# Small VectorE operations of the attention in another form, the state products moved ahead of it, and the second modulation's transposes one group later

## The chip, the cores and the metric

One core of a Trainium2 chip runs the whole program. The metric is the device time of one execution in microseconds (us); several executions are timed and their median is taken. Lower is better.

The engines of the core are TensorE (PE for its matmuls, PEld for its weight loads), VectorE (DVE), ScalarE (ACT), GpSimd (POOL) and SyncE (SP, which only starts transfers here). They run side by side, each through its own list of instructions in order, and wait for one another on counting semaphores.

## The reference

Two layers over 256 tokens of width 1024, all in float32. Each layer is

```python
mod = silu(c) @ ada_w[l] + ada_b[l]          # six vectors of 1024: the modulation
h = rmsnorm(x) * (1 + sc1) + sh1
proj = h @ w_in[l]                           # 1024 x 8208
out_a = conv_module(proj)                    # depthwise conv, layernorm over channels, silu
out_b = ssd(proj)                            # state space part: 16 heads, 2 chunks of 128 tokens
out_c = attention(proj)                      # 8 heads of 64, causal softmax over 256 tokens
x = x + g1 * ((g_a * out_a + g_b * out_b + g_c * out_c) @ mix_out[l])
h = rmsnorm(x) * (1 + sc2) + sh2
x = x + g2 * (swiglu(h) if l == 0 else top2_of_8_experts(h))
```

and one more RMSNorm stands at the end. The state space part needs, before its heads can start, the products `xdt = x * dt` (one factor per token and head) and `xdt * decay` for the first chunk, from which the state that the second chunk inherits is computed.

## The kernel before

Activations are kept transposed, channels in the 128 partitions and the 256 tokens along the free dimension. Weights stream in chunks of 1 MB: SyncE fills a ring of six slots, and each slot is filled again once a semaphore says that TensorE is through with it.

**The combined projection.** Each layer has 32 chunks (`w_chunk`, its matmuls are line 690; called `w_next(n)` from chunk 2 on). A chunk is 32 matmuls of 128x128 by 128x256. ScalarE copies the result out of PSUM (line 1339). TensorE computes chunks 20 to 31 in a loop over `i` from 0 to 11, and puts the attention and the state space part between them.

**The attention.** Heads go in four pairs. After chunk `20 + i`, for `i` from 1 to 4, TensorE does `probs_transpose` of pair `i - 1` (line 706), then `scores` of pair `i` (lines 700 and 701, not for `i = 4`), then `pv` of pair `i - 1` (lines 715 and 717). While TensorE computes a chunk, VectorE has one pair to do: for both heads `head_scores` (line 1616 adds the causal mask to the scores in PSUM, 1619 and 1620 take the maxima of the two query blocks, 1621 turns their signs), ScalarE takes the exponentials with their sums (1404 and 1405), and for both heads `head_probs` (1626 inverts the sums, 1627 and 1628 scale the two query blocks, 128 and 256 wide). VectorE ends the pair with a copy of the result of `pv` (1757), and only then begins the scores of the next pair.

**The state products.** Inside the first pair's turn (`if i == 1`) VectorE also computes `xdt`, two TENSOR_TENSOR of 1024 elements (line 1748), and `xdtd`, one more (line 1753). TensorE needs them only for line 881, after chunk 24. Ahead of the attention VectorE has the cumulated decays (1725, 1726), then waits for a sum of TensorE (line 844) and does the conv module's variance, inverse deviation and scaling (1728, 1730, 1731), then the mask on the state space part's scores (1736).

**The modulation.** The vectors `mod` are computed by GpSimd: for each of 24 column blocks per layer it multiplies a 1 MB weight block by `c` (line 609, 128x2048) and folds it in three additions to 128x256 (line 615: 128x1024, 128x512, 128x256), then starts the transfer of a later block (593). It does layer 0's blocks partly beside the attention of layer 0, and all of layer 1's beside layer 0's feed-forward. TensorE turns two blocks at a time (`ada_transpose(l, q)`, line 680, which waits for GpSimd's semaphore `apool_s`), and VectorE sums them (`ada_reduce`, line 1570).

**The feed-forward of layer 0.** Eleven groups of 256 hidden channels. In group `g` TensorE computes gate and up for two tiles (`gate_up`, line 762), then the down product of group `g - 1` (`down`, line 773), then `ada_transpose(1, g)`. VectorE multiplies gate by up (line 1815) and runs `ada_reduce(1, T // 2 - 1)` behind the tile pairs. In group 0 there is no down product. The last transposes and sums come after the last down product, while ScalarE copies the result out.

Where a semaphore is needed inside VectorE's own list, `then_wait` signals and waits at once.

Of the kernel before, what the change touches and what calls it, by code (L numbers as in the profile page):

```python
# [17 lines left out]
P = 128  # L18
D_MODEL, SEQ, DEPTH = 1024, 256, 2
KT = D_MODEL // P  # L20
TT = SEQ // P
# [72 lines left out]
def trunk(nc, x_cols, c_cols, par_cols, ada_units, dense_units, moe_units, out):  # L94
# [7 lines left out]
    with ctx:  # L102
# [520 lines left out]
        def _(pe):  # L623
# [154 lines left out]
            for l in range(DEPTH):  # L778
# [150 lines left out]
                if l == 0:  # L929

                    for g in range(GD):
                        gs, gn = slot_of(("g", 0, g))
                        us, un = slot_of(("u", 0, g))
                        pe.wait_ge(full[gs], gn)
                        pe.wait_ge(full[us], un)
                        for j in range(2):
                            pe.wait_ge(hm_s, 2 * g + j + 1)
                            gate_up(gs, us, j, hT, SEQ, g == 0 and j == 0)
                        if g:
                            dsl, dn = slot_of(("d", 0, g - 1))  # L940
                            pe.wait_ge(full[dsl], dn)
                            pe.wait_ge(hm_s, HM0 + 2 * g)
                            down(dsl, (g - 1) % 2, SEQ, g == 1, False)

                        ada_transpose(1, g)
                    dsl, dn = slot_of(("d", 0, GD - 1))
                    pe.wait_ge(full[dsl], dn)
                    pe.wait_ge(hm_s, HM0 + 2 * GD)
                    down(dsl, (GD - 1) % 2, SEQ, False, True)
                    ada_transpose(1, ADA_CHUNKS // 2 - 1)  # L950

                    pe.wait_ge(ye_s, 1)
                    pe.wait_ge(ared_s, ADA_CHUNKS - ADA_FIRST // 2)
                    for m in range(KT):
                        pe.wait_ge(cf_s, m + 1)
                        for t in range(TT):
                            last = nc.tensor.transpose(ps[:, 6 + m % 2, t * P:(t + 1) * P],
                                                       ysb[:, t, m * P:(m + 1) * P], ident[:, :])
                        last.then_inc(c_s, 1)
# [576 lines left out]
        def _(dve):  # L1536
# [74 lines left out]
            def head_scores(l, h):  # L1611
                b, n = h % 2, HEADS_A * l + h
                dve.wait_ge(sc_s, n + 1)
                if n >= 2:
                    dve.wait_ge(ptr_s, n - 1)
                v.scalar_tensor_tensor(sc[:, b, :], ps[:, 3 + b, 0:384], DH ** -0.5, amask[:, :],
                                       ALU.mult, ALU.add).then_inc(msk_s, 1)
                dve.wait_ge(msk_s, n + 1)
                v.reduce_max(smx[:, b, 0, 0:1], sc[:, b, 0:P], AX.X)
                then_wait(v.reduce_max(smx[:, b, 0, 1:2], sc[:, b, P:384], AX.X))  # L1620
                v.tensor_scalar(smx[:, b, 1, :], smx[:, b, 0, :], -1.0, None, ALU.mult).then_inc(mx_s, 1)

            def head_probs(l, h):
                b, n = h % 2, HEADS_A * l + h
                dve.wait_ge(ex_s, n + 1)
                then_wait(v.reciprocal(smx[:, b, 3, :], smx[:, b, 2, :]))
                v.tensor_scalar(sc[:, b, 0:P], sc[:, b, 0:P], smx[:, b, 3, 0:1], None, ALU.mult)
                v.tensor_scalar(sc[:, b, P:384], sc[:, b, P:384], smx[:, b, 3, 1:2], None, ALU.mult).then_inc(pr_s, 1)

            def seg_of(l, k):  # L1630

# [35 lines left out]
            for l in range(DEPTH):  # L1667
# [56 lines left out]
                dve.wait_ge(ac_s, l + 1)  # L1724
                then_wait(v.tensor_copy(acum[:, :, :], ps[:, 2, 336:368].rearrange("p (a b) -> p a b", a=2)))
                v.tensor_tensor(dec[:, 0, :], ps[:, 2, 368:384], acum[:, 0, :], ALU.subtract).then_inc(acs_s, 1)
                dve.wait_ge(cvar_s, l + 1)
                v.tensor_scalar(rs[:, 0, :], ps[:, 2, 0:SEQ], 1.0 / CONF_WIDTH, EPS, ALU.mult, ALU.add).then_inc(cvr_s, 1)
                dve.wait_ge(csd_s, l + 1)
# [10 lines left out]
                for i in range(1, 5):  # L1740
                    for h in (2 * i - 2, 2 * i - 1):
                        head_scores(l, h)
                    for h in (2 * i - 2, 2 * i - 1):
                        head_probs(l, h)
                    if i == 1:

                        for t in range(TT):
                            last = v.tensor_tensor(xdt[:, t, :].rearrange("p (h d) -> p h d", d=DH),
                                                   xs_tm[:, t, :].rearrange("p (h d) -> p h d", d=DH),
                                                   dts[:, 3, t, :].unsqueeze(2).broadcast_to([P, HEADS_S, DH]), ALU.mult)  # L1750
                        then_wait(last)
                        dve.wait_ge(dcy_s, l + 1)
                        v.tensor_tensor(xdtd.rearrange("p (h d) -> p h d", d=DH),
                                        xdt[:, 0, :].rearrange("p (h d) -> p h d", d=DH),
                                        dec[:, 1, :].unsqueeze(2).broadcast_to([P, HEADS_S, DH]), ALU.mult).then_inc(xd_s, 1)
                    dve.wait_ge(pv_s, HEADS_A * l + 2 * i)
                    v.tensor_copy(ao[:, i - 1, :], ps[:, 7, (i - 1) % 2 * SEQ:(i - 1) % 2 * SEQ + SEQ]).then_inc(ao_s, 1)
                for k in range(8):
# [51 lines left out]
                if l == 0:  # L1810
                    for T in range(2 * GD):
# [3 lines left out]
                        v.tensor_tensor(hm[:, g % 2, T % 2, :], sil[:, T % 2, :], ps[:, T % 2, SEQ:2 * SEQ],  # L1815
                                        ALU.mult).then_inc(hm_s, 1)

                        if T % 2 == 0 and T:
                            ada_reduce(1, T // 2 - 1, modn)
                    for q in range(GD - 1, ADA_CHUNKS // 2):  # L1820
                        ada_reduce(1, q, modn)
                    for m in range(KT):
                        dve.wait_ge(c_s, m + 1)
# [345 lines left out]
```

## Time and profile before

| | |
|---|---|
| timed runs | 1979.03 us median of 3 (1977.25 to 1979.48) |
| the profiled execution's own time | 1974.96 us |
| its span, first to last instruction | 1973.2 us |
| TensorE busy | 1829.3 us, 93% of the span |
| TensorE's mean granted clock | 0.967 of full |
| VectorE, ScalarE, GpSimd busy | 25%, 14%, 18% |
| HBM traffic | 533.93 MB, mean 271 GB/s |

Times inside the kernel are counted from the start of the span. Layer 0's projection and mixers run from about 32 to 404 us, its feed-forward from 412 to 654, layer 1's projection and mixers from 667 to 1019, the experts from about 1054 to 1955. A busy share counts an engine as busy while one of its instructions has started and not ended, so an instruction that stands waiting for something inside the chip counts as busy too. TensorE's granted clock is 1.00 at full speed (2.4 GHz) and 0.5 at the lower level (1.2 GHz); a stretch between these is a mixture.

### The profile page before, as it was taken

The numbers are of one execution on the slowest core, as the hardware profiler recorded it, in microseconds if no ns is written. First come the engines' busy times: TensorE is split into PE (matmuls) and PEld (weight loads), VectorE is DVE, ScalarE is ACT, GpSimd is POOL, SyncE is SP. The second block draws the span as 40 slices with busy tenths as digits, with TensorE's granted clock in tenths as the row PEclk, the third lists the DMA queues.
The fourth block names the chain that finished last, engine by engine and source line by source line (L and its number), as shares of the span: only waits on it lengthen the run. The fifth ranks groups of instructions, "written<-read, shape, count | busy, mean of one in ns | idle before, by whom it ended". The sixth has DMA issues, their size and how long they took to land.

```text
span 1973.2 us, 28343 instructions
## 1 busy us (share of the span) xinstructions
PE 1829.3 (93%) x11311; PEld 1296.3 (66%) x11312; DVE 490.6 (25%) x1079; ACT 279.4 (14%) x527; POOL 351.4 (18%) x215
## 2 busy tenths in 40 slices
PE   7999799989999899999988799998899969989886
PEld 5888588877777688888866387864344425555443
DVE  1794734110000276233323100001000010001002
ACT  2104212010000210523012000010000100010002
POOL 2609910059997000000000000000000000000000
PEclk9999899989999999999989799998899998999999
DMA  9645543156774444333556995579998899999995
GB/s 394 255 153 210 188 139 122 64 215 255 276 274 155 169 149 149 128 107 107 184 204 279 421 420 232 210 275 421 421 421 320 333 421 420 420 415 421 422 422 234
DMA packets 73851, 533.93 MB, mean 271 GB/s; under 512 B 8320, under 2 KB 8320, under 8 KB 8960
## 3 DMA queue, kind: packets, MB, share of 16 engines
q1 hardware_dynamic: 67680, 489.72, 62.9%
q0 software_dynamic: 5760, 41.95, 5.8%
q8 instruction: 94, 1.54, 0.3%
q10 hardware_dynamic: 288, 0.50, 0.1%
q14 instruction: 29, 0.24, 0.0%
HBM read 531.08 MB, written 1.05 MB: 270 GB/s over the span
## 4 chain that ended last, share of the span: by engine, by line
PE 76%; DMA 8%; SPq 7%; DVE 3%; ACT 2%; issue 2%; POOL 1%; ACTq 0%; DVEq 0%
PE ps L690 21%; PE ps L1068 11%; PE ps L753 8%; SPq L518 7%; PE ps L762 7%; PE ps L1212 6%; PE ps L1106 5%; DMA xc<-in_moe_units 4%; PE ps L773 4%; PE ps L1232 3%; PE ps L1144 2%; DMA sq<-in_moe_units 2%; DMA ring<-in_moe_units 1%; DMA misc<-in_ada_units 1%; PE ps L1175 1%
## 5 line engine op out<-in xcount | busy, mean ns | idle before, releaser
L690 PE MATMUL ps<-hT,ring 128*128 128x256 f32 x2048 | 455.5, 383 | 5.0 <-ACT hT L1334 5.0
L690 PEld LDWEIGHTS ps<-hT,ring 128*128 128x128 f32 x2048 | 390.7, 192 | 62.2 <-issue 8.3
L609 POOL TENSOR_TENSOR aring<-aring,ccol 128x2048 f32<-128x2048 f32 x40 | 145.4, 3634 | 234.4 <-ACT hT L1334 160.7
L762 PE MATMUL ps<-hT,ring 128*128 128x256 f32 x704 | 158.9, 388 | 4.0 <-ACT hT L1334 4.0
L762 PEld LDWEIGHTS ps<-hT,ring 128*128 128x128 f32 x704 | 136.6, 195 | 23.5 <-issue 4.4
L615 POOL TENSOR_TENSOR aring<-aring 128x1024 f32<-128x1024 f32 x80 | 148.6, 1858 | 6.3
L1068 PE MATMUL ps<-ring,hT 128*64 128x256 f32 (+2 forms) x1144 | 132.3, 362 | 5.9 <-DMA ring<-in_moe_units 5.9
L2001 DVE TENSOR_TENSOR proj<-proj,ps 128x256 f32<-128x256 f32 (+2 forms) x28 | 14.6, 521 | 412.3 <-PE ps L1068 412.3
L1068 PEld LDWEIGHTS ps<-ring,hT 128*64 128x64 f32 (+2 forms) x1144 | 74.8, 132 | 58.6 <-issue 34.3
L1702 DVE SCALAR_TENSOR_TENSOR misc<-cpad,par,misc 128x256 f32<-128x256 f32 x240 | 102.6, 502 | 0.0
L1339 ACT ACTIVATE proj<-ps 128x512 f32<-128x512 f32 x64 | 38.2, 596 | 328.9 <-PE ps L690 328.9
L753 PE MATMUL ps<-proj,ring 128*128 128x256 f32 x384 | 83.4, 379 | 0.0
L753 PEld LDWEIGHTS ps<-proj,ring 128*128 128x128 f32 x384 | 72.8, 190 | 9.9
L773 PE MATMUL ps<-ring,proj 128*128 128x512 f32 x176 | 77.3, 592 | 0.0
L1465 ACT ACTIVATE proj<-ps 128x256 f32<-128x256 f32 (+2 forms) x28 | 13.0, 464 | 366.7 <-PE ps L1068 366.7
L1815 DVE TENSOR_TENSOR proj<-proj,ps 128x256 f32<-128x256 f32 x22 | 9.3, 421 | 212.0 <-ACT proj L1437 212.0
L1212 PE MATMUL ps<-hT,ring 128*128 128x160 f32 x416 | 60.1, 300 | 1.3 <-DMA ring<-in_moe_units 1.3
L1212 PEld LDWEIGHTS ps<-hT,ring 128*128 128x128 f32 x416 | 57.5, 190 | 2.4 <-DMA ring<-in_moe_units 1.6
L753 PE MATMUL ps<-hT,ring 128*128 128x256 f32 x256 | 55.8, 380 | 3.0 <-DVE hT L1779 3.0
L773 PEld LDWEIGHTS ps<-ring,proj 128*128 128x128 f32 x176 | 33.4, 190 | 37.3 <-issue 36.8
L1144 PE MATMUL ps<-ring,hT 128*32 128x256 f32 x624 | 44.6, 420 | 12.0 <-DMA ring<-in_moe_units 11.4
L753 PEld LDWEIGHTS ps<-hT,ring 128*128 128x128 f32 x256 | 48.5, 190 | 10.3 <-DVE hT L1779 3.8
(358 smaller groups left out, 1993.3 us busy)
## 6 DMA issues: line engine op xcount, KB each, us to landing
ring<-in_moe_units SPq DMA_DIRECT2D x144, 1024.0 KB, 21.2
ring<-in_dense_units SPq DMA_DIRECT2D x121, 1024.0 KB, 4.9
aring<-in_moe_units SPq DMA_DIRECT2D x48, 1024.0 KB, 20.1
proj<-in_moe_units SPq DMA_DIRECT2D x48, 1024.0 KB, 20.1
aring<-in_ada_units POOLq DMA_DIRECT2D x40, 1024.0 KB, 6.2
extra<-in_moe_units SPq DMA_DIRECT2D x24, 1024.0 KB, 20.9
xc<-in_moe_units SPq DMA_DIRECT2D x24, 1024.0 KB, 21.7
misc<-in_moe_units SPq DMA_DIRECT2D x24, 1024.0 KB, 22.0
```

Source lines behind the costliest of these rows:

```text
L518: sp.dma_start(eslot[u % EXP_SLOTS], moe_units[ds(expert, 1), u].rearrange("e p n -> p (e n)")).then_inc(efull[u % EXP_SLOTS], 16)
L609: last = g.tensor_tensor(w, w, ccol[:, :].unsqueeze(2).broadcast_to([P, KT, 256]), ALU.mult)
L615: last = g.tensor_tensor(dst, w[:, 0:half_k, :], w[:, half_k:2 * half_k, :], ALU.add)
L690: last = mm(ps[:, n % 2, j * SEQ:(j + 1) * SEQ], wide(s)[:, k, j * P:(j + 1) * P], hT[:, k, :], start=(k == 0), stop=(k == KT - 1))
L753: last = mm(ps[:, idx % 2, j * SEQ:(j + 1) * SEQ], view(s)[:, k, (cols + j) * P:(cols + j + 1) * P], rhs[:, k, :], start=(k == 0), stop=(k ...
L762: last = mm(ps[:, j, c0:c0 + n], wide(w)[:, k, j * P:(j + 1) * P], x_src[:, k, 0:n], start=(k == 0), stop=(k == KT - 1))
L773: last = mm(dst, hm[:, b, j, t * P:t * P + rows], rows2(slot)[:, j, hf * 512:(hf + 1) * 512], start=(first and j == 0), stop=(stop and j = ...
L1068: last = mm(ps[rows * c:rows * (c + 1), bank, 4 * t0:4 * (t0 + rows)], xg[:, 4 * h + k, t0:t0 + rows], w[:, k, 4 * rows * c:4 * rows * (c ...
L1106: last = mm(dst, hmt[:, g % 2, h0:h0 + rows], w[:, i, cols], start=(g == 0 and j == 0), stop=(g == GE - 1 and j == 3))
L1144: last = mm(ps[r0:r0 + n, bank, 0:SEQ], xg[:, 4 * h + k, 0:n], w[:, k, SEQ * c:SEQ * (c + 1)], start=(h == 0 and k < 2), stop=(h == 1 and ...
L1212: last = mm(ps[:, j % 2, c0:c0 + n], w[:, k, j * P:(j + 1) * P], xg[:, 4 * h + k, 0:n], start=(h == 0 and k == 0), stop=(h == 1 and k == 3))
L1702: v.scalar_tensor_tensor(cacc[:, m, :], cpad[:, m, ds(k, SEQ)], cwcol[:, l, ds(k * CT + m, 1)], cacc[:, m, :], ALU.mult, ALU.add).then_inc ...
```

## The change

Three edits.

1. In `head_scores` and `head_probs` three VectorE instructions that read one tensor (TENSOR_SCALAR, lines 1621, 1627, 1628) become SCALAR_TENSOR_TENSOR, which reads the same tensor a second time: `x * -2 + x` in place of `x * -1`, and `min(x * s, x)` in place of `x * s` (`s` is at most 1 and `x` is not negative).
2. The three state products leave the first pair's turn and go ahead of the conv module's variance on VectorE's list, behind the cumulated decays, with a wait for ScalarE's copies of the first four of the transposed tiles that they read.
3. In layer 0's feed-forward `ada_transpose(1, q)` comes after group `q + 1` instead of group `q`, with the last two after the last down product, and VectorE's `ada_reduce` moves with it.

```diff
-                        ada_transpose(1, g)
+                        if g:
+                            ada_transpose(1, g - 1)
 ...
-                    ada_transpose(1, ADA_CHUNKS // 2 - 1)
+                    for q in range(GD - 1, ADA_CHUNKS // 2):
+                        ada_transpose(1, q)
 ...
-                v.tensor_scalar(smx[:, b, 1, :], smx[:, b, 0, :], -1.0, None, ALU.mult).then_inc(mx_s, 1)
+                v.scalar_tensor_tensor(smx[:, b, 1, :], smx[:, b, 0, :], -2.0, smx[:, b, 0, :],
+                                       ALU.mult, ALU.add).then_inc(mx_s, 1)
 ...
-                v.tensor_scalar(sc[:, b, 0:P], sc[:, b, 0:P], smx[:, b, 3, 0:1], None, ALU.mult)
-                v.tensor_scalar(sc[:, b, P:384], sc[:, b, P:384], smx[:, b, 3, 1:2], None, ALU.mult).then_inc(pr_s, 1)
+                v.scalar_tensor_tensor(sc[:, b, 0:P], sc[:, b, 0:P], smx[:, b, 3, 0:1], sc[:, b, 0:P], ALU.mult, ALU.min)
+                v.scalar_tensor_tensor(sc[:, b, P:384], sc[:, b, P:384], smx[:, b, 3, 1:2], sc[:, b, P:384],
+                                       ALU.mult, ALU.min).then_inc(pr_s, 1)
 ...
                 v.tensor_tensor(dec[:, 0, :], ps[:, 2, 368:384], acum[:, 0, :], ALU.subtract).then_inc(acs_s, 1)
+                dve.wait_ge(xse_s, 5 * l + 4)
+                for t in range(TT):
+                    last = v.tensor_tensor(xdt[:, t, :].rearrange("p (h d) -> p h d", d=DH),
+                                           xs_tm[:, t, :].rearrange("p (h d) -> p h d", d=DH),
+                                           dts[:, 3, t, :].unsqueeze(2).broadcast_to([P, HEADS_S, DH]), ALU.mult)
+                then_wait(last)
+                dve.wait_ge(dcy_s, l + 1)
+                v.tensor_tensor(xdtd..., xdt[:, 0, :]..., dec[:, 1, :]..., ALU.mult).then_inc(xd_s, 1)
                 dve.wait_ge(cvar_s, l + 1)
 ...
-                    if i == 1:
-                        (the same five instructions)
 ...
-                        if T % 2 == 0 and T:
-                            ada_reduce(1, T // 2 - 1, modn)
-                    for q in range(GD - 1, ADA_CHUNKS // 2):
+                        if T % 2 == 0 and T > 2:
+                            ada_reduce(1, T // 2 - 2, modn)
+                    for q in range(GD - 2, ADA_CHUNKS // 2):
                         ada_reduce(1, q, modn)
```

## Rows read from the trace of the kernel before

**Rows 1.** The page, part 1: busy time, share of the span, instructions

```profile
PE 1829.3 (93%) x11311; PEld 1296.3 (66%) x11312; DVE 490.6 (25%) x1079; ACT 279.4 (14%) x527; POOL 351.4 (18%) x215
```

**Rows 2.** Waits of PE: total us, times, longest

```profile
PE ps L706 <- DVE heads L1628: 14.1, 5, 8.9
...
PE ps L680 <- POOL proj L615: 3.8, 1, 3.8
```

**Rows 3.** Chunks 21-24, both layers: length; busy PE, PEld, DVE, ACT, POOL; clock, DMA

```profile
189.20:249.54 60.34, 46.25 (x223) 35.12 (x221) 47.03 (x63) 16.07 (x47) 56.94 (x32) 0.86 0.54 201
826.32:866.74 40.42, 40.01 (x223) 32.55 (x221) 20.58 (x63) 15.72 (x47) 0.00 (x0) 1.00 0.34 121
```

**Rows 4.** Costliest VectorE groups by form: count, busy us, mean ns, idle before

```profile
L1621 DVE TENSOR_SCALAR smx<-smx 128x2 f32<-128x2 f32 x16 | 14.4, 900 | 0.6
...
L1627 DVE TENSOR_SCALAR heads<-heads,smx 128x128 f32<-128x128 f32 x16 | 14.4, 899 | 0.6
```

**Rows 5.** Timeline, layer 0: first and last VectorE instruction of pairs 1 and 2

```profile
189.31 0.56 DVE L1616 SCALAR_TENSOR_TENSOR heads<-ps,amask 128x384 f32<-128x384 f32 x1 [1.03 <-PE ps L701]
...
196.34 0.34 DVE L1628 TENSOR_SCALAR heads<-heads,smx 128x256 f32<-128x256 f32 x1
...
205.91 0.54 DVE L1616 SCALAR_TENSOR_TENSOR heads<-ps,amask 128x384 f32<-128x384 f32 x1
...
216.00 0.34 DVE L1628 TENSOR_SCALAR heads<-heads,smx 128x256 f32<-128x256 f32 x1
```

**Rows 6.** Timeline, layer 0: what VectorE does between pairs 1 and 2

```profile
196.60 5.76 DVE L1748 TENSOR_TENSOR proj<-proj,dts 128x1024 f32<-128x1024 f32 x2
202.39 3.26 DVE L1753 TENSOR_TENSOR sq<-proj,dec 128x1024 f32<-128x1024 f32 x1
205.57 0.41 DVE L1757 COPY proj<-ps 128x256 f32<-128x256 f32 x1
```

**Rows 7.** Between chunks 21/22 and chunks 22/23 of layer 0, columns as in Rows 3

```profile
196.20:198.88 2.68, 2.67 (x23) 1.60 (x21) 2.68 (x4) 1.38 (x3) 2.36 (x3) 1.00 0.58 134
214.92:220.12 5.20, 4.63 (x22) 2.71 (x22) 1.38 (x3) 0.98 (x2) 4.80 (x4) 0.52 0.31 77
```

**Rows 8.** Timeline, early layer 0: GpSimd beside the convolution's VectorE steps

```profile
76.36 3.62 POOL L609 TENSOR_TENSOR aring<-aring,ccol 128x2048 f32<-128x2048 f32 x1
```

**Rows 9.** Line 1702, 77-80.5 and 82.8-84.5 us: count, ns min/median/max, starts

```profile
L1702 DVE SCALAR_TENSOR_TENSOR misc<-cpad,par,misc x2: 2569/3462/4354, 75.9 to 80.2; 128x256 f32<-128x256 f32 x2
L1702 DVE SCALAR_TENSOR_TENSOR misc<-cpad,par,misc x2: 945/1214/1484, 82.7 to 84.1; 128x256 f32<-128x256 f32 x2
```

**Rows 10.** Prices of wide operations, whole trace: count, ns min/median/max

```profile
L1714 DVE SCALAR_TENSOR_TENSOR xc<-proj,par,xc x72: 473/478/485, 131.9 to 776.0; 128x255 f32<-128x255 f32 x24, 128x254 f32<-128x254 f32 x24, 128x253 f32<-128x253 f32 x24
L1628 DVE TENSOR_SCALAR heads<-heads,smx x16: 340/344/348, 195.4 to 859.3; 128x256 f32<-128x256 f32 x16
```

**Rows 11.** Timeline, layer 0, ahead of the attention: VectorE, GpSimd

```profile
172.62 3.69 POOL L615 TENSOR_TENSOR aring<-aring 128x1024 f32<-128x1024 f32 x2
...
179.79 0.42 DVE L1728 TENSOR_SCALAR rs<-ps 128x256 f32<-128x256 f32 x1 [8.33 <-PE ps L844]
```

**Rows 12.** Timeline, layer 1: pair 2's last VectorE instruction, TensorE's use of it

```profile
840.41 0.35 DVE L1628 TENSOR_SCALAR heads<-heads,smx 128x256 f32<-128x256 f32 x1
...
842.76 0.71 PE L706 MATMUL ps<-ident,heads 128*128 128x128 f32 x5
```

**Rows 13.** Feed-forward, group 0's end and group 1's two tiles, columns as in Rows 3

```profile
429.02:433.75 4.73, 0.90 (x4) 0.91 (x5) 0.42 (x1) 0.38 (x1) 4.25 (x5) 0.76 0.81 277
433.75:442.93 9.18, 9.18 (x33) 7.70 (x33) 0.00 (x0) 0.00 (x0) 8.63 (x6) 0.75 0.76 317
442.95:449.84 6.89, 6.89 (x34) 6.06 (x32) 1.02 (x2) 0.38 (x1) 6.73 (x3) 1.00 0.42 152
```

**Rows 14.** Timeline, feed-forward: GpSimd's last step of blocks 1 and 3

```profile
432.07 0.72 POOL L615 TENSOR_TENSOR proj<-aring 128x256 f32<-128x256 f32 x1
...
450.28 0.73 POOL L615 TENSOR_TENSOR proj<-aring 128x256 f32<-128x256 f32 x1
```

## What the change will do: the prediction

> **What bounds the kernel now.** I read the page's busy shares first, then TensorE's waits, then the busy times of short stretches, and last the timeline of VectorE and GpSimd. TensorE is busy 93% of the span [rows 1], so time can only be won where it stands idle or runs at its lower clock. Of its waits, two belong to the places that the change touches [rows 2]: line 706, the transposes of the probabilities, waits for VectorE's line 1628 for 14.1 us in all, five times, once for 8.9 us; line 680, the modulation's transposes, waits once, 3.8 us, for GpSimd.
>
> How much the attention loses is seen by setting the two layers side by side. Chunks 21 to 24 with what stands between them take 60.34 us in layer 0 and 40.42 us in layer 1 [rows 3], with the same 223 matmul records. The difference, 19.9 us, is the most that this place can give. The two rows also say where it comes from: GpSimd is busy for 56.94 us of the first stretch and for nothing of the second, VectorE is busy 47.03 us against 20.58 with the same 63 instructions, and the granted clock is 0.86 against 1.00. So VectorE is slower beside GpSimd. The costliest VectorE groups show it [rows 4]: 16 sign changes of 128x2 elements take 900 ns in the mean, 16 scalings of 128x128 take 899 ns, and 16 scalings of 128x256, twice the work, only 344 ns [rows 10]. The first two stand waiting inside the instruction; the third always rides in directly behind a scaling that has just waited.
>
> **Edit 1, the other form.** The question is whether SCALAR_TENSOR_TENSOR with two SBUF tensors escapes this wait. The trace before has that form beside a busy GpSimd, in the convolution: line 1702 reads cpad and misc, both in SBUF, costs about 470 ns when nothing is in its way (the 128x255 rows of line 1714 say 478 [rows 10]), and around 76 to 85 us four of them in a row take 4354, 2569, 1484 and 945 ns [rows 9]. The first runs out at 80.3 us, just behind GpSimd's 128x2048 product of 76.36 to 79.98 [rows 8]; less their own 0.47 us the four waited 3.9, 2.1, 1.0 and 0.5 us, a mean of 1.9, which falls in step with GpSimd's ever shorter steps. So the new form waits like the old one, and I book no wait as removed.
>
> The Trainium skill speaks against this edit too: its page "SBUF — State Buffer", section "Who interferes with whom", says that a VectorE instruction with two SBUF inputs contends with a GpSimd instruction that reads SBUF, and that whichever issues first keeps the shared port pair for its whole length while the other is blocked. By that rule the edit trades one blocked form for another. The trace agrees, with the 4.35 us row.
>
> What the form costs: the 256 wide scaling goes from 344 to 478 ns, +0.13 us [rows 10]. The 128 wide one has no row in this form; I bound it at nothing below, since at 256 the old form is the shorter, and above by not more than the wide one's +0.13; I take +0.05, since the difference goes with the width. The sign change has two elements and I take nothing. That is 0.18 us per head, 0.36 per pair, over four pairs of layer 0 a loss of 1.4 us (0.9 to 2.1). In layer 1 it is covered: pair 2's last scaling ends at 840.41 + 0.35 = 840.76 and TensorE comes for it at 842.76 [rows 12], 2.0 us later, and the pairs repeat. Without that cover it would be another 1.4.
>
> **Edit 2, the state products.** In layer 0 they hold VectorE from 196.60 to 205.57 (5.76 and 3.26 us, with waits inside them) [rows 6]. TensorE ended pair 1's `pv` when chunk 22 began, at 198.88 [rows 7], so the copy of line 1757 could have started at about 198.95. It starts at 205.57. The second pair's scores are behind it on VectorE's list, and TensorE's chunk 23 behind those. Taking the products away starts pair 2's chain 205.57 - 198.95 = 6.6 us sooner: +6.6.
>
> Where they go: VectorE is idle for 8.33 us up to 179.79 [rows 11], so from about 171.5. GpSimd runs there as well (3.69 us of line 615 from 172.62 [rows 11]), so I price them as they stood, waits and all: 171.5 + 5.76 + 3.26 = 180.5 us. That is 0.7 us past the variance's start. Queued behind them are the variance, the inverse and the scaling of the conv module, then ScalarE's silu, and behind it the exponentials of pair 1. Pair 1's first VectorE step waits for TensorE until 189.31 [rows 5], so a step that is 0.7 us late comes to nothing and I book 0. The bad end is one more wait of the longest kind, 3.9 us [rows 9], which pair 1 could not hide: 4 us. The good end is 0. The products are also three instructions that block GpSimd in their turn and so shift its phase against pair 1. In layer 1 GpSimd is silent, TensorE has no wait there, and the move is worth nothing.
>
> What is late next: the pairs themselves. A pair's chain, from the mask to the last scaling, takes 189.31 to 196.68 = 7.4 us for pair 1 and 205.91 to 216.34 = 10.4 us for pair 2 [rows 5]. A chunk takes about 7 us, so pair 1 just fits and the others don't. Which it is depends on what GpSimd is doing when each of them asks, and that lot is drawn again for all four. I take the four lots as worth the same in sum as before: 0. If all four drew pair 1's, three pairs would gain up to 3.0 and the best is about +8; if pair 1 drew pair 2's and the others fell no better, -4.
>
> The clock: after the 8.9 us stall the short matmuls between chunks 22 and 23 took 5.20 us at a granted clock of 0.52, where the same ones between 21 and 22 took 2.68 at 1.00 [rows 7]. That is 2.5 us for one long stall. The stall becomes about a third as long but stays: I book +1.0 (0 to 2.5).
>
> Layer 0's attention: 6.6 - 1.4 + 0 + 0 + 1.0 = 6.2 us won.
>
> **Edit 3, the transposes one group later.** TensorE ends group 0 at 429.02 and waits for block 1 of GpSimd, whose last step runs from 432.07 to 432.79 [rows 14]; with the transposes it loses 4.73 us until 433.75 [rows 13]. It then starts group 1 at the lower clock: the first tile takes 9.18 us at 0.75, the second 6.89 at 1.00, 2.3 us more [rows 13]. After the change TensorE goes from group 0 straight into group 1, so both go: 4.73 + 2.29 = 7.0 us. The two weight chunks of group 1 have long been asked for, since they need only slots that the mixing product gave back. At the end of group 1, at about 429 + 3 x 7 = 450 us (two tiles of 6.9 [rows 13] and a down product, which I take to be as long as a tile), block pair 0 has been ready since 432.8; GpSimd makes a pair every 18.2 us (432.07 to 450.28 [rows 14]) and TensorE then asks for one every 21, so the wait doesn't come back. The transposes that leave group 0 are done after the last down product, beside ScalarE's copy of the result, and so is VectorE's last sum; I book 0. If the clock came back no sooner than now, only 4.7 would be left.
>
> **The sum.** 6.2 + 7.0 = 13.2 us. The profiled execution took 1974.96 us (span 1973.2), which gives 1961.8 for its like; the median of the timed runs is 4.1 us higher, 1979.03, and gives 1965.8. All that follows (layer 1, the experts) starts when this work is done, so the gain passes through. The ends: 1.2 in the attention (6.6 - 1.4 - 4) and 4.7 in the feed-forward make 5.9, 1973.1; 6.6 - 0.9 + 8 + 2 = 15.7 and 7.0 make 22.7, 1956.3.
>
> **The rivals.**
>
> A, the waits go. If the three-operand form did slip past GpSimd, layer 0's pairs would run as layer 1's: 19.9 us won there [rows 3], the longer form being covered as in layer 1, and 7.0 in the feed-forward: 26.9, so 1952.1 us. For it: the form of line 1616, which reads PSUM and SBUF, shows 0.54 to 0.56 us beside GpSimd [rows 5]. Against it: the four rows of line 1702 [rows 9], which have just the operands of the new scalings.
>
> B, slower: the wide scaling loses its ride. Today none of its 16 waits (340 to 348 ns [rows 10]): it slips in behind the 128 wide one, before GpSimd asks again. In the new form the narrow one lasts longer, and each of the four in a row of line 1702 lost its turn to GpSimd [rows 9]. If all 8 wide scalings of layer 0 wait the mean 1.9 us, that is 15.2 us; the four stalls of TensorE grow by 3.8 us each and bring the lower clock with them, between 0 and the 2.5 us of [rows 7], say 1.5 each, 6.0. Then 13.2 - 15.2 - 6.0 = -8.0: 1987.0 us. It decides from 13.2 / 8 = 1.65 us per wide scaling.
>
> C, hardly any change: the attention's 6.2 is eaten by worse lots (-4) and by a late variance step (-4 more), and the feed-forward keeps 4.7: 2.9 us, 1976.1 us.
>
> **How the numbers follow.** Forecast 1965.8 with 0.73, A 0.12, B 0.07, C 0.08. A difference of 0.2%, 4.0 us, is about what a measurement of this kernel can tell from none. The forecast's own range and A lie on the faster side: 0.85. C is the same: 0.08. B is slower: 0.07. For 8 times in 10 the range must reach beyond 1956.3 to A, since B and C alone take 0.15: 1951 to 1974.5.
>
> **What would show it.** In the attention of layer 0, lines 1621 and 1627 in the new form should still show instructions of over 1 us each time GpSimd runs (right), or none over 0.6 us (A). The 256 wide form should read about 0.48 us throughout; if its mean in layer 0 is above 1.5, it is B. Pair 2's mask (line 1616) should start within 1 us of the start of chunk 22, not 7 us after. The variance of line 1728 should start at 179.8 to 180.5. Chunks 21 to 24 of layer 0 should take 54 us (45 to 59). In the feed-forward line 680 should have no wait for GpSimd, and group 1's first tile should take 6.9 us at a clock of 1.00. I am wrong if the stretches after 1054 us change their length.

## The result, and the profile after

The changed kernel takes 1981.65 us (median of 20 runs, 1978.77 to 1984.77). The kernel before, in 20 runs beside it, took 1979.26 (1975.32 to 1984.17). The ratio is 1.0013, with a 95% interval of 1.0007 to 1.0019: 2.4 us slower, within 0.2% of no change. The forecast was 1965.8.

The profiled execution of after took 1981.52 us. Its page says:

```profile
span 1979.7 us, 28343 instructions
...
PE 1838.5 (93%) x11311; PEld 1300.8 (66%) x11312; DVE 499.2 (25%) x1079; ACT 279.6 (14%) x527; POOL 350.4 (18%) x215
```

The instruction counts are those of [rows 1], but VectorE is busy 8.6 us longer and TensorE 9.2 us. Where that lies is read from short stretches of after, with the columns of [rows 3]: chunks 21 to 24 of layer 0, the same of layer 1, and group 1 of the feed-forward's tiles.

```profile
192.22:259.91 67.69, 48.25 (x223) 36.14 (x222) 50.15 (x60) 16.37 (x47) 58.89 (x35) 0.82 0.50 187
829.06:869.50 40.44, 40.03 (x223) 32.55 (x222) 18.64 (x62) 14.82 (x47) 0.00 (x0) 1.00 0.32 111
...
437.90:451.83 13.93, 13.93 (x66) 12.28 (x65) 0.84 (x2) 0.77 (x2) 13.14 (x9) 1.00 0.82 328
```

Layer 0's attention grew from 60.34 us [rows 3] to 67.69, although three long VectorE instructions had left it. Layer 1's stayed at 40.4. Group 1 of the feed-forward runs at a clock of 1.00 with no gap ahead of it: 13.93 us, where the transposes and the two tiles took 4.73 + 9.18 + 6.89 = 20.8 [rows 13], so 6.9 us are won there. TensorE's waits in after name the place of the loss:

```profile
PE ps L706 <- DVE heads L1631: 19.4, 6, 6.4
```

Line 706 waits 19.4 us in six waits, where it was 14.1 in five [rows 2]; the wait of line 680 for GpSimd is gone. In the numbering of after, line 1618 is the mask, 1623 the sign, 1630 the 128 wide scaling (the narrow one), 1631 the 256 wide one. VectorE's groups of after between 190 and 262 us (count, then busy us and mean ns):

```profile
L1630 DVE SCALAR_TENSOR_TENSOR heads<-heads,smx 128x128 f32<-128x128 f32 x8 | 18.7, 2338 | 0.3
L1631 DVE SCALAR_TENSOR_TENSOR heads<-heads,smx 128x256 f32<-128x256 f32 x8 | 12.4, 1547 | 0.0
L1623 DVE SCALAR_TENSOR_TENSOR smx<-smx 128x2 f32<-128x2 f32 x8 | 8.7, 1084 | 0.3
```

The wide scaling takes 1547 ns in the mean. None of its 16 took more than 348 before [rows 10]. Its lines between 194 and 206 us, with GpSimd beside them, show how (start, length):

```profile
194.81 3.71 POOL L615 TENSOR_TENSOR aring<-aring 128x1024 f32<-128x1024 f32 x2
...
197.30 1.37 DVE L1630 SCALAR_TENSOR_TENSOR heads<-heads,smx 128x128 f32<-128x128 f32 x1
198.59 1.01 DVE L1631 SCALAR_TENSOR_TENSOR heads<-heads,smx 128x256 f32<-128x256 f32 x1
198.60 0.72 POOL L615 TENSOR_TENSOR proj<-aring 128x256 f32<-128x256 f32 x1
...
199.62 0.59 POOL L593 DMA_DIRECT2D aring<-in_ada_units  x1 [0.30 <-POOL proj L615]
199.72 4.29 DVE L1630 SCALAR_TENSOR_TENSOR heads<-heads,smx 128x128 f32<-128x128 f32 x1
...
200.23 3.61 POOL L609 TENSOR_TENSOR aring<-aring,ccol 128x2048 f32<-128x2048 f32 x1
...
203.92 2.34 POOL L615 TENSOR_TENSOR aring<-aring 128x1024 f32<-128x1024 f32 x1
203.93 2.62 DVE L1631 SCALAR_TENSOR_TENSOR heads<-heads,smx 128x256 f32<-128x256 f32 x1
```

The four scalings of pair 1 last 1.37, 1.01, 4.29 and 2.62 us. They end at 198.67, 199.60, 204.01 and 206.55, each 0.15 to 0.3 us after a step of GpSimd has ended (198.52, 199.32, 203.84, 206.26). In the kernel before, the same pair's first two and their neighbour on GpSimd were:

```profile
191.70 3.70 POOL L615 TENSOR_TENSOR aring<-aring 128x1024 f32<-128x1024 f32 x2
...
194.18 1.30 DVE L1627 TENSOR_SCALAR heads<-heads,smx 128x128 f32<-128x128 f32 x1
195.41 0.34 DVE L1628 TENSOR_SCALAR heads<-heads,smx 128x256 f32<-128x256 f32 x1
195.48 0.85 POOL L615 TENSOR_TENSOR proj<-aring 128x256 f32<-128x256 f32 x1
```

There the wide scaling starts 0.07 us ahead of GpSimd's next step and has its 0.34 us undisturbed; it is GpSimd's step that is lengthened, from 0.72 to 0.85. In after the two start together, and the wide scaling is the one that waits. This looks like rival B, in which the wide scaling no longer slips in behind the narrow one. That it is B, and which instruction does it, the experiments had to show.

### The profile page after: what moved, and what is told of

Its sections match the earlier page's. It is cut to its first block, busy times and chain, and to the rows that moved or that the text cites. A ratio compares the mean times of both kernels' runs of the same rounds, so it can differ in the third digit from the quotient of the medians.

```text
span 1979.7 us, 28343 instructions
## 1 busy us (share of the span) xinstructions
PE 1838.5 (93%) x11311; PEld 1300.8 (66%) x11312; DVE 499.2 (25%) x1079; ACT 279.6 (14%) x527; POOL 350.4 (18%) x215
## 4 chain that ended last, share of the span: by engine, by line
PE 78%; SPq 8%; DMA 7%; DVE 4%; ACT 2%; issue 2%; ACTq 0%; DVEq 0%
PE ps L690 21%; PE ps L1070 11%; SPq L518 8%; PE ps L762 8%; PE ps L753 8%; PE ps L1214 6%; PE ps L1108 6%; PE ps L773 4%; PE ps L1234 3%; DMA xc<-in_moe_units 3%; PE ps L1146 2%; DMA ring<-in_moe_units 1%; DMA aring<-in_moe_units 1%; DMA misc<-in_ada_units 1%; DVE heads L1630 1%
## 5 line engine op out<-in xcount | busy, mean ns | idle before, releaser
L2004 DVE TENSOR_TENSOR proj<-proj,ps 128x256 f32<-128x256 f32 (+2 forms) x28 | 14.6, 521 | 414.5 <-PE ps L1070 414.5
L753 PEld LDWEIGHTS ps<-hT,ring 128*128 128x128 f32 x256 | 48.5, 190 | 10.3 <-DVE hT L1782 3.8
```

The lines of the kernel that those rows point to most:

```text
L753: last = mm(ps[:, idx % 2, j * SEQ:(j + 1) * SEQ], view(s)[:, k, (cols + j) * P:(cols + j + 1) * P], rhs[:, k, :], start=(k == 0), stop=(k ...
```

## The experiments

All times are medians beside runs of the kernel before in the same session. "The stretch" is chunks 21 to 24 of layer 0 with what stands between them.

| kernel | median us (range, runs) | before beside it | ratio, 95% interval | stretch, us |
|---|---|---|---|---|
| edit 1 alone | 1988.43 (1985.73 to 1989.91, 6) | 1979.68 | 1.0039, 1.0027 to 1.0052 | 68.49 |
| edit 2 alone | 1972.89 (1965.79 to 1974.84, 7) | 1979.68 | 0.9951, 0.9934 to 0.9969 | 53.69 |
| edit 3 alone | 1971.71 (1970.09 to 1973.55, 5) | 1979.68 | 0.9961, 0.9948 to 0.9973 | 60.28 |
| edits 2 and 3 | 1962.92 (1957.86 to 1970.51, 6) | 1979.68 | 0.9917, 0.9896 to 0.9938 | 52.69 |
| 2, 3, narrow scaling new | 1979.27 (1975.16 to 1983.56, 11) | 1979.06 | 1.0001, 0.9992 to 1.0009 | 66.80 |
| 2, 3, wide scaling new | 1956.30 (1952.54 to 1967.97, 6) | 1979.06 | 0.9889, 0.9866 to 0.9911 | 53.41 |
| 2, 3, sign new | 1960.53 (1959.01 to 1967.80, 4) | 1979.92 | 0.9901, 0.9885 to 0.9918 | 57.21 |
| after, GpSimd nearly silent | 1949.93 (1 run) | 1979.06 | | 40.42 |
| 2, 3, ScalarE scales | 1951.16 (1948.17 to 1955.58, 5) | 1979.06 | 0.9852, 0.9840 to 0.9865 | 40.42 |
| 2, 3, GpSimd shifted | 1955.14 (1953.09 to 1957.23, 4) | 1979.92 | 0.9880, 0.9864 to 0.9897 | 45.65 |

### The three edits apart

**Edit 1 alone.** The kernel before, with only this:

```
-v.tensor_scalar(smx[:, b, 1, :], smx[:, b, 0, :], -1.0, None, ALU.mult)...
+v.scalar_tensor_tensor(smx[:, b, 1, :], smx[:, b, 0, :], -2.0, smx[:, b, 0, :], ALU.mult, ALU.add)...
-v.tensor_scalar(sc[:, b, 0:P], sc[:, b, 0:P], smx[:, b, 3, 0:1], None, ALU.mult)
-v.tensor_scalar(sc[:, b, P:384], sc[:, b, P:384], smx[:, b, 3, 1:2], None, ALU.mult)...
+v.scalar_tensor_tensor(sc[:, b, 0:P], sc[:, b, 0:P], smx[:, b, 3, 0:1], sc[:, b, 0:P], ALU.mult, ALU.min)
+v.scalar_tensor_tensor(sc[:, b, P:384], sc[:, b, P:384], smx[:, b, 3, 1:2], sc[:, b, P:384], ALU.mult, ALU.min)...
```

> Edit 1 alone (the three-operand form, nothing moved). Theory RIDE: the loss in layer 0's attention comes from the form, because the 256 wide scaling no longer follows the 128 wide one before GpSimd asks; then this kernel is 8 to 16 us slower than before, chunks 21 to 24 of layer 0 take 68 to 76 us instead of 60.3, and line 1629 (the wide scaling) shows instructions of 1 to 4 us. Theory PHASE: the loss comes from where the products now stand, which shifts GpSimd against the pairs; then this kernel is 0 to 3 us slower, only by the form's own length, and the stretch stays at 60 to 62 us.

```profile
193.04:261.53 68.49, 47.12 (x222) 35.26 (x221) 55.26 (x63) 16.25 (x47) 59.70 (x35) 0.83 0.52 189
```

It costs 8.75 us at the median, and the stretch 8.15 us in the profile. Its wide scaling (line 1629 there) takes 471 to 2616 ns, median 1014: it waits as in after. So the loss belongs to edit 1 and needs neither of the others.

**Edit 2 alone.** The kernel before with the products moved:

```
+dve.wait_ge(xse_s, 5 * l + 4)
+for t in range(TT):
+    last = v.tensor_tensor(xdt[:, t, :]...)
...
 dve.wait_ge(cvar_s, l + 1)
...
-if i == 1:
-    for t in range(TT):
-        last = v.tensor_tensor(xdt[:, t, :]...)
```

> Edit 2 alone (the state products ahead of the attention, old form). Theory RIDE: 5 to 9 us faster, the stretch of chunks 21 to 24 in layer 0 takes 51 to 56 us. Theory PHASE: no gain or slower (0 to +8 us), the stretch takes 60 to 68 us.

```profile
190.57:244.26 53.69, 45.81 (x222) 34.69 (x221) 36.98 (x60) 16.56 (x48) 50.45 (x30) 0.90 0.58 208
```

The stretch is 6.65 us shorter, the median 6.8 (ratio 0.9951). The wide scaling stays at 340 to 342 ns.

**Edit 3 alone.** The kernel before with the transposes and their sums one group later:

```
-ada_transpose(1, g)
+if g:
+    ada_transpose(1, g - 1)
...
-if T % 2 == 0 and T:
-    ada_reduce(1, T // 2 - 1, modn)
+if T % 2 == 0 and T > 2:
+    ada_reduce(1, T // 2 - 2, modn)
```

> Edit 3 alone (modulation transposes one group later). Both theories: 7 us faster (5 to 9), no wait of line 680 for GpSimd, the first tile of group 1 at full clock. If the gain were lost later on (in the experts), it would be under 3 us here.

```profile
190.84:251.12 60.28, 46.27 (x223) 35.17 (x222) 46.96 (x63) 16.05 (x47) 56.88 (x32) 0.86 0.54 202
```

It wins 8.0 us at the median (0.0039 of 1979.68 is 7.7) and leaves the attention as it was, 60.28 against 60.34. The wait of line 680 is gone.

**Edits 2 and 3 together**, the changed kernel with the old form of line 1621 and lines 1627 and 1628 of before:

```
-v.scalar_tensor_tensor(smx[:, b, 1, :], ...)
-v.scalar_tensor_tensor(sc[:, b, 0:P], ...)
-v.scalar_tensor_tensor(sc[:, b, P:384], ...)
+v.tensor_scalar(smx[:, b, 1, :], ...)
+v.tensor_scalar(sc[:, b, 0:P], ...)
+v.tensor_scalar(sc[:, b, P:384], ...)
```

> Edits 2 and 3 without edit 1. Theory RIDE: 12 to 16 us faster than before, the sum of the two. Theory PHASE: 0 to 7 us faster, edit 3's gain less what the products' new place costs.

```profile
191.24:243.93 52.69, 45.71 (x223) 34.95 (x221) 36.95 (x60) 16.62 (x48) 49.45 (x30) 0.90 0.55 198
```

VectorE's groups of this kernel between 190 and 262 us, to be set beside those of after above:

```profile
L1629 DVE TENSOR_SCALAR heads<-heads,smx 128x128 f32<-128x128 f32 x8 | 12.1, 1512 | 0.3
L1623 DVE TENSOR_SCALAR smx<-smx 128x2 f32<-128x2 f32 x8 | 11.8, 1476 | 0.3
...
L1630 DVE TENSOR_SCALAR heads<-heads,smx 128x256 f32<-128x256 f32 x8 | 2.7, 341 | 0.0
```

The two edits win 16.8 us at the median (0.83%, 16.4 by the ratio). Against this kernel, edit 1 in after costs 1981.65 - 1962.92 = 18.7 us, of which 67.69 - 52.69 = 15.0 us stand in the stretch. (The two profiled executions do not enter it alike: GpSimd issues a load 1.38 us behind the start of chunk 21 here, at 192.62, and 1.71 us ahead of it in after, at 190.51. The next group of runs has no such difference.) The groups say from where: wide scalings +9.7 us of busy time (12.4 against 2.7), narrow ones +6.6, signs -3.1.

The four kernels together show an interaction. Edit 2 alone takes 6.65 us off the stretch (60.34 to 53.69). On top of edit 1 it takes off 0.8 (68.49 to 67.69). Edit 1 doesn't add a fixed price; it sets a length of its own, and what edit 2 wins is lost in it.

### Which of the three instructions

Three reasons could stand behind the loss. One: the wide scaling comes too late, because the narrow one ahead of it lasts longer. Two: the wide scaling in the new form is itself what loses its turn. Three: the changed sign shifts everything behind it. The next kernels are "edits 2 and 3" with a single instruction in the new form.

**The narrow scaling alone:**

```
-v.tensor_scalar(sc[:, b, 0:P], sc[:, b, 0:P], smx[:, b, 3, 0:1], None, ALU.mult)
+v.scalar_tensor_tensor(sc[:, b, 0:P], sc[:, b, 0:P], smx[:, b, 3, 0:1], sc[:, b, 0:P], ALU.mult, ALU.min)
```

> Edits 2 and 3 with only the 128 wide scaling in the three-operand form; the 256 wide one stays a TENSOR_SCALAR. Theory LATE: what loses the ride is the narrow scaling's own length, 352 ns against 285: the wide one then asks no longer 0.07 us before GpSimd's next step but with it. Then the wide scaling (line 1630), unchanged, waits in layer 0 (instructions of 0.9 us and more) and the kernel falls back to about the changed kernel's time, 10 to 20 us over the one with edits 2 and 3 alone. Theory KIND: the wide scaling loses because it has two SBUF inputs itself. Then line 1630 stays at 0.34 us and the time within 2 us of edits 2 and 3 alone.

```profile
189.15:255.95 66.80, 50.37 (x223) 37.30 (x221) 48.14 (x60) 16.77 (x48) 61.49 (x38) 0.82 0.52 185
```

**The wide scaling alone:**

```
-v.tensor_scalar(sc[:, b, P:384], sc[:, b, P:384], smx[:, b, 3, 1:2], None, ALU.mult)...
+v.scalar_tensor_tensor(sc[:, b, P:384], sc[:, b, P:384], smx[:, b, 3, 1:2], sc[:, b, P:384], ALU.mult, ALU.min)...
```

> Edits 2 and 3 with only the 256 wide scaling in the three-operand form; the 128 wide one stays a TENSOR_SCALAR. Theory LATE: the wide one keeps its ride, 0.48 us each time, and the kernel is within 3 us of edits 2 and 3 alone. Theory KIND: it waits, 1 to 2.6 us each, and the kernel is 10 to 20 us slower than edits 2 and 3 alone.

```profile
189.11:242.52 53.41, 45.28 (x222) 34.69 (x221) 37.58 (x60) 16.54 (x48) 50.16 (x30) 0.90 0.54 196
```

The wide scaling's own line in layer 0, first with only the narrow one changed, then with only itself changed (count, ns min/median/max):

```profile
L1630 DVE TENSOR_SCALAR heads<-heads,smx x8: 340/1151/4159, 197.3 to 245.4; 128x256 f32<-128x256 f32 x8
```

```profile
L1630 DVE SCALAR_TENSOR_TENSOR heads<-heads,smx x8: 471/472/474, 197.2 to 237.1; 128x256 f32<-128x256 f32 x8
```

This decides which instruction it is. The two kernels enter the stretch alike (chunk 21 starts at 189.15 and 189.11, GpSimd's load at 190.57 and 190.53, as in "edits 2 and 3", 1.4 us behind). The wide scaling waits in its old, unchanged form as soon as the narrow one ahead of it is in the new form, and it doesn't wait in its new form when the narrow one is in the old. The second reason falls, and the narrow scaling is the one that does it: the stretch is 66.80 us with it and 53.41 with the wide one. That its length does it, and not its second operand, is read from the starts of the wide scalings, further down; no run lengthened the narrow one without giving it the operand. At the median the narrow one alone gives back all that edits 2 and 3 win (1.0001).

The wide one's median, 1956.3, is lower than the 1962.92 of edits 2 and 3 without it. Its stretch isn't shorter (53.41 against 52.69), and the two ranges overlap over 10 us, so I read no gain into it, although it is 6.6 us where I had expected at most 3.

**The sign alone:**

```
-v.tensor_scalar(smx[:, b, 1, :], smx[:, b, 0, :], -1.0, None, ALU.mult)...
+v.scalar_tensor_tensor(smx[:, b, 1, :], smx[:, b, 0, :], -2.0, smx[:, b, 0, :], ALU.mult, ALU.add)...
```

> Edits 2 and 3 with only the sign change in the three-operand form. Its two forms last the same (160 and 168 ns) and no second instruction rides behind it, so I expect within 3 us of edits 2 and 3 alone (1962.9 us beside a before of 1979.7). If any three-operand form in the pairs were harmful by its kind, it would be 5 us slower or more.

```profile
190.89:248.10 57.21, 47.38 (x222) 35.61 (x221) 39.29 (x60) 16.14 (x47) 53.57 (x33) 0.88 0.55 196
```

The median is 1960.53, ratio 0.9901 against 0.9917 without the new sign: no price. The profiled stretch is 4.5 us longer than that of edits 2 and 3, with the wide scaling at 340 to 342 ns; this was also the slowest of its four runs (1967.80). The third reason falls.

### Is it GpSimd, and is it phase

**GpSimd nearly silent.** After, in which GpSimd leaves out the product and the first two additions for blocks 13 to 23 and keeps the last addition and the loads; so part of the modulation isn't computed:

```
-last = g.tensor_tensor(w, w, ccol[:, :].unsqueeze(2).broadcast_to([P, KT, 256]), ALU.mult)
-for half_k in (4, 2, 1):
+short = ADA_EARLY <= n < ADA_CHUNKS
+if not short:
+    last = g.tensor_tensor(w, w, ccol[:, :].unsqueeze(2).broadcast_to([P, KT, 256]), ALU.mult)
+for half_k in (1,) if short else (4, 2, 1):
```

> The changed kernel, with GpSimd's product and first two additions left out for the eleven column blocks that it does beside layer 0's attention (the modulation is then another one; only the last addition, 0.72 us, is left of each). If GpSimd's steps are the whole of the excess, chunks 21 to 24 of layer 0 take 41 to 44 us (layer 1: 40.4) where the changed kernel takes 67.9, and the kernel is 20 to 27 us faster than the changed one. If the form or the new order has a cost of its own there, the stretch stays above 48 us.

```profile
190.22:230.64 40.42, 40.01 (x222) 32.55 (x221) 18.68 (x60) 15.72 (x47) 1.86 (x3) 1.00 0.50 182
```

All three instructions are in the new form and the stretch is that of layer 1, 40.42 us at a clock of 1.00. VectorE is busy 18.68 us; in the stretch of after it was 50.15, so 31.5 us of that were waiting. The new form's own length costs nothing here: in this stretch the whole price comes from GpSimd's steps. Its one run is 31.7 us under after, more than the 20 to 27 expected; 27.3 of them are the stretch's (67.69 - 40.42), and most of the rest lies where the profiled executions scatter anyway (chunk 21 starts 2.0 us sooner, and the experts take 3.4 us less than in after).

**GpSimd shifted.** Edits 2 and 3, with GpSimd's block 13 held until a later step of the projections. No instruction is longer or shorter:

```
 if n == ADA_EARLY:
-    pool.wait_ge(xv_s, 3)
+    pool.wait_ge(ev_s, 2 + 18)
```

> Edits 2 and 3, with GpSimd's column block 13 and all behind it held back until ScalarE has copied projection chunk 17 (some 12 us later, one whole turn of GpSimd's 9.1 us and a third). Nothing of the pairs' own work changes, only how GpSimd stands to it. If the waits are a matter of phase, the stretch of chunks 21 to 24 in layer 0 changes by up to 6 us either way against 52.7 us, and the median moves with it; if they follow from the pairs' own order, it stays within 1 us.

```profile
189.40:235.05 45.65, 42.16 (x222) 33.20 (x221) 30.20 (x60) 18.16 (x52) 42.88 (x26) 0.96 0.57 208
```

The stretch falls from 52.69 to 45.65 us and the median by 7.8, to 1955.14. GpSimd's load beside pair 1 now starts 3.26 us behind chunk 21 (192.66 against 189.40) where it was 1.38, a shift of 1.9 us. With the same VectorE instructions, where GpSimd's cycle stands against the pairs is worth 7 us.

**ScalarE scales.** Edits 2 and 3, with the instructions that waited removed from VectorE: the scores are computed negated (with the mask's fill negated too), the reduce takes the minimum, so no sign change is left, and ScalarE multiplies by the inverse sums:

```
+v.tensor_reduce(smx[:, b, 1, 0:1], sc[:, b, 0:P], AX.X, ALU.min)
+v.tensor_reduce(smx[:, b, 1, 1:2], sc[:, b, P:384], AX.X, ALU.min).then_inc(mx_s, 1)
...
+a_(sc[:, b, 0:P], sc[:, b, 0:P], ACT.Exp, bias=smx[:, b, 1, 0:1], scale=-1.0, ...)
...
+a_(sc[:, b, 0:P], sc[:, b, 0:P], ACT.Copy, scale=smx[:, b, 3, 0:1])
+a_(sc[:, b, P:384], sc[:, b, P:384], ACT.Copy, scale=smx[:, b, 3, 1:2]).then_inc(pr_s, 1)
```

> Edits 2 and 3, and no VectorE instruction of a pair left that has to wait for GpSimd: the masked scores are formed with the opposite sign, so that a minimum replaces maximum and sign change, and ScalarE scales the probabilities after VectorE's reciprocals. If the waits of lines 1621 and 1627 are all that is left of the excess, chunks 21 to 24 of layer 0 take 41 to 44 us and the kernel takes 1950 to 1956 us, 1.2 to 1.4% faster than before. If ScalarE becomes the late one, line 706 waits for ScalarE in both layers and the gain is under 18 us.

```profile
193.47:233.89 40.42, 40.01 (x223) 32.55 (x221) 11.50 (x36) 21.25 (x63) 38.19 (x22) 1.00 0.64 232
```

ScalarE's narrow scaling in this kernel, in layer 0:

```profile
L1414 ACT ACTIVATE heads<-heads,smx x8: 384/386/388, 196.8 to 226.2; 128x128 f32<-128x128 f32 x8
```

GpSimd is busy for 38.19 of the 40.42 us, and the attention runs as if it weren't there: line 706 (707 in this kernel) no longer appears among the waits, and each of ScalarE's narrow scalings takes 384 to 388 ns. 1951.16 us, ratio 0.9852, beats both kernels, by 28 us and by 30.5.

## Why the prediction was wrong

**Rival B happened, and the step that failed is in the sizing of edit 1.** The sum has edit 1 at 1.4 us, its instructions' added length, and at no added wait; the runs show 15.0 us in the stretch, most of it waits of the two scalings for GpSimd and the lower clock behind them, and 18.7 at the median. I wrote that the narrow scaling has no row in the new form, took +0.05 us for it, booked only lengths, and gave the lost ride a chance of 0.07. The row now exists; the narrow scaling over the whole trace, in after:

```profile
L1630 DVE SCALAR_TENSOR_TENSOR heads<-heads,smx x16: 350/352/4293, 197.3 to 860.9; 128x128 f32<-128x128 f32 x16
```

and in the kernel before:

```profile
L1627 DVE TENSOR_SCALAR heads<-heads,smx x16: 285/424/4146, 194.2 to 859.1; 128x128 f32<-128x128 f32 x16
```

It lasts 352 ns undisturbed where it lasted 285: +67 ns, against my 50. As a length that is nothing. As an interval it is all. In the kernel before the narrow scaling's own 0.285 us end at 194.18 + 1.30 = 195.48, so they began at 195.20, 0.20 us before GpSimd's pair of steps ended (191.70 + 3.70 = 195.40). In after its 0.352 us end at 198.67 and began at 198.32, again 0.20 us before that pair's end (194.81 + 3.71 = 198.52). GpSimd's next step starts 0.08 us after the end in both. The wide scaling follows 0.07 us before the narrow one's end: at +0.01 before, at +0.07 after, against GpSimd's +0.08. The ride had a margin of 0.07 us and the edit used 0.067 of it, which leaves the two level. I could have set the edit against this margin from the timeline of before, since both starts, 195.41 and 195.48, stood in it: my +0.05 for the narrow one would just have kept the ride, my upper bound of +0.13 would have lost it. I read the 16 undisturbed rows [rows 10] as a property of the place and not as a margin.

All wide scalings of layer 0, in the ten profiled kernels that have them on VectorE beside a working GpSimd, say the same. Starts are read from the timelines, to 0.01 us:

| narrow scaling | where the wide one starts | how many | its length, us |
|---|---|---|---|
| old form, 7 kernels | 0.06 to 0.08 us ahead of a step of GpSimd | 34 | 0.34, new form 0.47: no wait |
| old form, 7 kernels | 0.29 or 0.30 us ahead of a load's issue | 22 | the same: no wait |
| new form, 3 kernels | within 0.01 us of a step of GpSimd | 17 | 0.88 to 2.62: all wait |
| new form, 3 kernels | 0.23 us into a load's issue, a product behind it | 2 | 4.16: both wait |
| new form, 3 kernels | no step of GpSimd close behind | 5 | 0.34, new form 0.48: no wait |

So it is the 0.07 us of start that sorts them, in whichever form the wide scaling is. And since the narrow one's work begins about 0.20 us before the end of GpSimd's step in either form, the second operand does not make it begin later; what remains is its length.

The Trainium skill's rule that I cited (page "SBUF — State Buffer", section "Who interferes with whom": whichever issues first keeps the shared port pair) bears just on this race for the turn. The trace agrees with it where the order can be read: 0.07 us ahead, GpSimd's step was the one lengthened (0.85 against 0.72 us). Where both start within 0.01 us the timeline can't say which issued first; there the wide scaling took 1.01 us instead of 0.48.

**What the lost ride cost.** B priced 8 wide scalings at 1.9 us each, 15.2, and 6.0 for the clock: 21.2. Measured, the wide scalings of layer 0 waited 12.4 - 8 x 0.48 = 8.6 us, the narrow ones 18.7 - 8 x 0.352 = 15.9, against 12.1 - 8 x 0.285 = 9.8 without the edit, and the signs about 3 us less. So less than I gave B on the wide ones (1.1 us each), and 6 us on the narrow ones, which B had left out: a late wide scaling makes the next narrow one ask at another point of GpSimd's cycle, here just as the next load is being issued. TensorE's busy time rose from 45.71 to 48.25 us, its clock in the stretch from 0.90 to 0.82 down: 2.5 us. In sum 15.0 in the profile and 18.7 at the median. B's threshold, 1.65 us per wide scaling, counted the wide ones alone and so stood too high.

**Why it doesn't average out.** I had taken the four lots as worth the same in sum. In after they are not lots. The copy that ends each pair in VectorE's list:

```profile
210.65 0.43 DVE L1760 COPY proj<-ps 128x256 f32<-128x256 f32 x1 [4.11 <-PE ps L717]
...
228.91 0.42 DVE L1760 COPY proj<-ps 128x256 f32<-128x256 f32 x1 [4.12 <-PE ps L717]
...
247.17 0.42 DVE L1760 COPY proj<-ps 128x256 f32<-128x256 f32 x1 [4.11 <-PE ps L717]
```

They stand 18.26 us apart, twice, which is two blocks of GpSimd, 18.2 us where nothing holds them up [rows 14]. Each pair starts at the same point of GpSimd's cycle as the one before it and draws the same waits again: the four scalings of pairs 1, 2 and 3 take 1.37, 1.01, 4.29 and 2.62 us each time. This is what after's profiled execution does, and not a rule of the new form: with the narrow scaling alone the copies are 15.2, 16.3 and 17.2 us apart, with edit 1 alone 15.8 and 18.1, and both are slow as well. That such a lock is why edit 2 won only 0.8 us on top of edit 1 is likely, but not shown.

**Edit 2** was right in what it frees, and lucky in the number. It was priced at 6.6 us plus 1.0 of clock. Alone it took 6.65 us off the stretch and 6.8 off the median, and the stretch's clock went from 0.86 to 0.90. Pair 2's mask started 0.5 us behind the start of chunk 22 (204.34 against 203.84), as written. But the four lots were not the old ones: from mask to last scaling pair 1 took 9.8 us where it took 7.4, and pair 2 6.3 where it took 10.4; pairs 3 and 4 took 10.1 each, after 10.3 and 9.5. That these changes nearly cancel (-1.2 us in sum, booked as 0) was not foreseen. The place ahead of the attention costs nothing, as booked, by rows of after:

```profile
174.38 5.25 DVE L1733 TENSOR_TENSOR proj<-proj,dts 128x1024 f32<-128x1024 f32 x2
179.67 1.63 DVE L1738 TENSOR_TENSOR sq<-proj,dec 128x1024 f32<-128x1024 f32 x1
...
182.79 0.42 DVE L1742 TENSOR_SCALAR rs<-ps 128x256 f32<-128x256 f32 x1 [1.49 <-PE ps L844]
```

The products took 6.9 us, not the 9.0 they took with their waits inside the attention [rows 6], and VectorE stood idle 1.49 us before the variance, waiting for TensorE.

**Edit 3** was right: 7.0 forecast, 6.9 in group 1 and the gap before it in the profile, 8.0 at the median alone.

**Layer 1** was right: the longer forms are covered, 40.44 us against 40.42.

**The check list.** It named B by its sign, "if its mean in layer 0 is above 1.5, it is B": it is 1547 ns. No wait of line 680, group 1 at 1.00 and pair 2's mask 0.5 us behind chunk 22 (211.00 against 210.49) came as written. The variance did not: it started at 182.79 us, not at 179.8 to 180.5, having waited 1.49 us for TensorE, which also came to chunk 21 3.0 us later. The stretch, forecast at 54 us with ends of 45 and 59, took 67.69. With the form left out, the sum would have been 13.2 + 1.4 = 14.6 for a measured 16.8. The stretches after 1054 us, which were not to change, are longer in the profile, which the next paragraph takes up.

**The profiled spans** differ by 6.5 us, more than the 2.4 of the medians. 3.0 of that lie ahead of chunk 21 (192.22 against 189.20) and 4.7 in the experts: from the start of layer 1's last long run of line 753 to the end it is 982.0 us before, 986.7 after. The experiments, whose code is the same there, start chunk 21 at 189.1 to 193.5 and need 983.0 to 987.8 for the experts. I take both for scatter between executions; what makes it stays open. The runs of edit 2 alone lie in two groups, three at 1965.8 to 1966.7 and four at 1972.9 to 1974.8, so its gain at the median, 6.8 us, is that of the slower group, and the faster one gains 13 to 14. That would fit a phase that falls one way or the other, but no run here shows it.

## What to carry to other kernels

Where one engine's instruction slips in ahead of another's, read from the timeline by how much: before any instruction ahead of it is made longer, set the added nanoseconds against that margin, since here losing the turn cost the rest of GpSimd's step and then shifted every later request. A form that does the same work with more operands was no way past contention; an engine or an operand that doesn't compete is, as ScalarE did here with longer instructions and 1.5% less time. When several edits are bundled, run them apart: here two good ones of 16.8 us hid behind one bad one of 18.7.

## What the runs showed of the hardware that I had not expected

The turn between VectorE and GpSimd was decided within hundredths of a microsecond: 34 starts at 0.06 us or more ahead of a step of GpSimd never waited, 17 starts within 0.01 us of one always did. With the instruction ahead of it in the form that is 67 ns longer, an unchanged 0.34 us instruction lasted 1.15 us in the median and up to 4.16.

The longest waits span two things of GpSimd, the issue of a load and the product behind it. In the kernel with only the narrow scaling changed:

```profile
225.96 0.88 DVE L1630 TENSOR_SCALAR heads<-heads,smx 128x256 f32<-128x256 f32 x1
...
226.99 0.59 POOL L593 DMA_DIRECT2D aring<-in_ada_units  x1 [0.30 <-POOL sq L615]
227.22 4.16 DVE L1630 TENSOR_SCALAR heads<-heads,smx 128x256 f32<-128x256 f32 x1
227.61 3.62 POOL L609 TENSOR_TENSOR aring<-aring,ccol 128x2048 f32<-128x2048 f32 x1
```

The wide scaling asks at 227.22, inside the 0.59 us of the load's issue and 0.39 us before the product starts, and still ends only at 231.38, behind the product's end at 231.23. In after the narrow scaling does the same at 199.72 (4.29 us, first timeline above), and in the kernel before one in the old form took 4.15 us. A request that falls into the issue has not got ahead of what comes next. It is the product that is waited for, not the issue: in after the last pair's last two scalings start at 254.47 and 254.74, inside the issue of GpSimd's last load there (254.37, 0.59 us), with no product behind it, and take 0.35 and 0.48 us.

And GpSimd's phase is worth as much as an edit: with identical VectorE instructions the stretch took 45.65 or 52.69 us, by when GpSimd's block 13 began.
